# Retention in chunks of 128, V and gate as one product, sample states spread over its steps, and the last projections by token group together with the final stage

## The edit

Retention works in chunks of 128, four to a step: four score products, four state updates and a rounded copy of the state for each chunk. V and gate come from one product of 512 columns per chunk. Four samples of the head's 16 are put into each step, one step late, and the sample state is updated in place in one of six buffers; its loads are issued by SyncE four samples ahead, and its layout in memory has 512 consecutive values for each partition. The square root of the retention norm is a power on GpSimd between the two halves of the rotation of k. The last projection takes one token group at a time for all its channels, and from the second group on the final stage of the tiles of the group before stands between its products.

The added lines of the diff, cut to the core (what they replace stands in the listing above; tables, memory layout and further helpers for the samples are left out):

```diff
+        def pe_vg(pe, s, c):
+            h, g = s // 4, s % 4
+            w = W(W_RET + 2 * h + 1)
+            if g == 0 and c == 0:
+                wait_w(pe, W_RET + 2 * h + 1)
+            if c % 2 == 0:
+                pe.wait_ge(*r_prod.at(s, c // 2, 3))
+            mm8(pe, bank[c][:], lambda k: hT[:, k, g * 512 + c * 128:g * 512 + (c + 1) * 128], lambda k: w[:, k, :]).then_inc(*vg_mm.up(s, c))
+        def pe_st(pe, s, c):
+            if c == 0:
+                pe.wait_ge(*v_out.at(s, 3))
+                pe.wait_ge(*kt_out.at(s, 3))
+            elif c == 1:
+                pe.wait_ge(*rs_out.at(s))
+            else:
+                pe.wait_ge(*st_out.at(s, c - 2))
             for d in range(2):
+                ins = pe.matmul(bank[4 + c % 2][:, d * 256:(d + 1) * 256], lhsT=kdt[:, c, d * 128:(d + 1) * 128], rhs=vtm[:, c, :], start=True, stop=True)
+            ins.then_inc(*st_mm.up(s, c))
+        def pe_out(pe, s):
+            g = s % 4
+            pe.wait_ge(*qd_out.at(s))
+            for c in range(4):
+                if c % 2 == 0:
+                    pe.wait_ge(*st_out.at(s, 2 + c // 2))
+                first = g == 0 and c == 0
+                if not first:
+                    pe.wait_ge(*(st_bf.at(s, c - 1) if c > 0 else st_bf.at(s - 1, 3)))
+                o = bank[4 + c // 2][:, (c % 2) * 256:(c % 2) * 256 + 256]
+                ins = pe.matmul(o, lhsT=stm[:, c * 128:(c + 1) * 128], rhs=vtm[:, c, :], start=True, stop=first)
+                if not first:
+                    for d in range(2):
+                        ins = pe.matmul(o, lhsT=rqd[:, d * 512 + c * 128:d * 512 + (c + 1) * 128], rhs=Sbf[(4 * s + c) % 5][:, d, :], start=False, stop=d == 1)
+                if c % 2:
+                    ins.then_inc(*o_mm.up(s, c // 2))
+        def pe_sample(pe, n):
+            h, b = n // 16, n % 16
+            if b == 0:
+                pe.wait_ge(*qs_out.at(h))
+                if h > 0:
+                    pe.wait_ge(*sx_norm.at(h - 1, 1))
+            if n % 4 == 0:
+                pe.wait_ge(*kd_out.at(n // 4))
+            pe.wait_ge(*ss_bf.at(n))
+            for e in range(2):
+                o = bank[6][:, e * 128 + b * 8:e * 128 + b * 8 + 8]
+                pe.matmul(o, lhsT=vtmS[:, e * 128:(e + 1) * 128], rhs=stmS[:, b * 8:b * 8 + 8], start=True, stop=False)
+                for d in range(2):
+                    ins = pe.matmul(o, lhsT=Ssbf[n % 4][:, d, e * 128:(e + 1) * 128], rhs=rqdS[:, d * 128 + b * 8:d * 128 + b * 8 + 8], start=False, stop=d == 1)
+            ins.then_inc(*sx_mm.up(n))
+            if n % 4 > 0:
+                pe.wait_ge(*ss_new.at(n - 1))
+            elif b == 0:
+                pe.wait_ge(*kts_out.at(h))
+            else:
+                pe.wait_ge(*ot_out.at(n // 4 - 1, 1))
+            for d in range(2):
+                ins = pe.matmul(bank[7][:, d * 256:(d + 1) * 256], lhsT=kdm[n % 4][:, d * 128:(d + 1) * 128], rhs=vtmS, start=True, stop=True)
+            ins.then_inc(*sk_mm.up(n))
         def pe_ret(pe):
+            for s in range(16):
+                h, g = s // 4, s % 4
+                pe_qk(pe, s, 0, 0)
+                if s > 0:
+                    pe_st(pe, s - 1, 2)
+                if g == 1 and h > 0:
+                    pe_sss(pe, h - 1)
+                pe_qk(pe, s, 0, 1)
+                if s > 0:
+                    pe_st(pe, s - 1, 3)
+                if g == 1:
+                    pe_ssc(pe, h)
+                pe_qk(pe, s, 1, 0)
+                if g == 1:
+                    pe_skt(pe, h)
+                pe_qk(pe, s, 1, 1)
+                if s > 0:
+                    pe_out(pe, s - 1)
+                pe_vg(pe, s, 0)
+                if s > 0:
+                    pe_sample(pe, 4 * s - 4)
+                pe_vg(pe, s, 1)
+                if s > 0:
+                    pe_sample(pe, 4 * s - 3)
+                if g == 0:
+                    pe_sqk(pe, h)
+                pe_vg(pe, s, 2)
+                if s > 0:
+                    pe_sample(pe, 4 * s - 2)
+                pe_kt(pe, s)
+                pe_vg(pe, s, 3)
+                if s > 0:
+                    pe_sample(pe, 4 * s - 1)
+                if g == 0:
+                    pe_svg(pe, h)
+                pe_sc(pe, s)
+                if s > 0:
+                    pe_ot(pe, s - 1)
+                pe_st(pe, s, 0)
+                pe_st(pe, s, 1)
+        def pe_last(pe):
+            for g in range(5):
+                n = width(g)
+                for c in range(8):
+                    q = g * 8 + c
+                    w = W(W_P0 + c // 2)
+                    if g == 0 and c % 2 == 0:
+                        wait_w(pe, W_P0 + c // 2)
+                    if c == 0:
+                        pe.wait_ge(*(ot_out.at(12 + g, 1) if g < 4 else sx_ob.at(3, 1)))
+                    if q < 2:
+                        pe.wait_ge(*rg_silu.at(15, 3))
+                    else:
+                        pe.wait_ge(*y_out.at(0, q - 2))
+                    b = 2 * (q % 2)
+                    mm8(pe, bank[b][:, 0:n], lambda k: w[:, k, (c % 2) * 128:(c % 2) * 128 + 128], lambda k: ob[:, k, sl(g)]).then_inc(*y_mm.up(0, q))
+                    mm8(pe, bank[b + 1][:, 0:n], lambda k: w[:, k, 256 + (c % 2) * 128:256 + (c % 2) * 128 + 128], lambda k: hT[:, k, sl(g)]).then_inc(*gl_mm.up(0, q))
                     if g == 0:
+                        if c < 2:
+                            pe_st(pe, 15, 2 + c)
+                        if c == 2:
+                            pe_out(pe, 15)
+                        if c >= 2 and c < 6:
+                            pe_sample(pe, 58 + c)
+                        if c == 6:
+                            pe_ot(pe, 15)
+                        if c == 7:
+                            pe_sss(pe, 3)
+                    elif c % 2 and g < 4:
+                        pe_final(pe, (g - 1) * 4 + c // 2)
+            for t in range(12, NTILE):
+                pe_final(pe, t)
+        def pe_final(pe, t):
+            if t == 0:
+                wait_wo(pe, 0)
+                wait_wo(pe, 1)
+                pe.wait_ge(*ot_out.at(15, 1))
+                pe.wait_ge(*sx_norm.at(3, 1))
+            if t % 4 == 0:
+                pe.wait_ge(*merged.at(0, (t // 4) * 8 + 7))
+            for j in range(2):
+                if t >= 2:
+                    pe.wait_ge(*f_add.at(t - 2, j))
+                mm8(pe, bank[4 + 2 * (t % 2) + j][:], lambda k: mgd[:, k, t * 128:(t + 1) * 128], lambda k: wo[j][:, k, :]).then_inc(*f_mm.up(t, j))
+        def act_sample(act, n):
+            act.wait_ge(*ss_in[n % 6].at(n))
+            if n >= 4:
+                act.wait_ge(*sx_mm.at(n - 4))
+            act.copy(out=Ssbf[n % 4].rearrange("p c e -> p (c e)"), in_=Ss32[n % 6]).then_inc(*ss_bf.up(n))
+        def act_state(act, s, c):
+            if s % 4 == 3 and c == 3:
+                return
+            act.wait_ge(*st_out.at(s, c))
+            act.copy(out=Sbf[(4 * s + c + 1) % 5].rearrange("p c e -> p (c e)"), in_=S32[c % 2]).then_inc(*st_bf.up(s, c))
         def act_ret(act):
+            for s in range(16):
+                h, g = s // 4, s % 4
+                if g == 1 and h > 0:
+                    act_ssq(act, h - 1)
+                if s > 0:
                     for c in range(4):
+                        act_state(act, s - 1, c)
+                    for n in range(4 * s - 4, 4 * s):
+                        act_sample(act, n)
+                if g == 1:
+                    act.wait_ge(*kts_tr.at(h))
+                    if h > 0:
+                        act.wait_ge(*kd_out.at(4 * h - 1))
+                    act.copy(out=ktS, in_=bankh[7][:, 0:256]).then_inc(*kts_out.up(h))
+                if s > 0:
+                    act_squares(act, s - 1)
+                for c in range(3):
+                    act_vg(act, s, c)
+                act_kt(act, s)
+                act_vg(act, s, 3)
+                if g == 0:
+                    act_svg(act, h)
+                if s > 0:
+                    act_ot(act, s - 1)
+        def dve_norm(dve, s):
+            dve.wait_ge(*o_rstd.at(s))
+            if s > 0:
+                dve.wait_ge(*ot_tr.at(s - 1))
+            for c in range(4):
+                ins = dve.scalar_tensor_tensor(out=onb[:, c, :], in0=bank[4 + c // 2][:, (c % 2) * 256:(c % 2) * 256 + 256], scalar=o_rs[s % 2][:, c:c + 1],
+                                               in1=gate[(4 * s + c) % 5], op0=ALU.mult, op1=ALU.mult)
+            ins.then_inc(*o_norm.up(s))
+        def dve_sample(dve, n):
+            dve.wait_ge(*sk_mm.at(n))
+            dve.scalar_tensor_tensor(out=Ss32[n % 6], in0=Ss32[n % 6], scalar=CDS[n // 16], in1=bank[7][:], op0=ALU.mult, op1=ALU.add).then_inc(*ss_new.up(n))
         def dve_ret(dve):
+            for s in range(16):
+                h, g = s // 4, s % 4
+                if s > 0:
+                    dve_state(dve, s - 1, 2)
+                    dve_state(dve, s - 1, 3)
```

(191 more changed lines are left out.)

790 lines of the change are left out of this document (292 added, 498 removed).

## The computation

```python
def mixer_layer(x, ...):
    h = rms_norm(x, norm_g)
    (rq, rk, rv, rg, cu, cb, cc, cg, mq, mg, gl) = split(h @ w_in)
    q = rotary(rq, pos); k = rotary(rk, pos) * RET_DK ** -0.5; v = rv
    o, new_ret = retention(q, k, v, ret_state)
    o = o * rsqrt(mean(o * o) + EPS) * ret_norm_g
    y_ret = (o * silu(rg)) @ w_ret_o
    y_conv = (cb * conv * silu(cg)) @ w_conv_o        # conv3 of cc * cu
    y_mem = (softmax(mq . mem_k) . mem_v * silu(mg)) @ w_mem_o
    g_ret, g_conv, g_mem = split(sigmoid(gl + b_gate))
    return x + (g_ret * y_ret + g_conv * y_conv + g_mem * y_mem) @ w_out, new_ret, new_conv

def retention(q, k, v, S):      # per head, exact for any chunk length C
    for each chunk of C tokens:
        s = (q @ k.T) * inner                         # gamma^(i-j) for j <= i, else 0
        o = s @ v + (q @ S) * q_dec
        S = S * gamma^C + (k * k_dec).T @ v
```

## Where the time went without the edit

| | |
|---|---|
| time of the kernel, median of 2 runs | 1682.31 us (1602.79 and 1761.84) |
| profiled execution, its own time | 1610.22 us |
| its span, slowest core | 1608.7 us (cores 1566.2 to 1608.7) |
| TensorE busy | 1299.6 us, 81% |
| VectorE busy | 582.3 us, 36% |
| ScalarE busy | 462.4 us, 29% |
| GpSimd busy | 399.4 us, 25% |
| chain that ended last | TensorE 64%, VectorE 10%, ScalarE 8%, DMA 7% |
| DMA, mean rate | 85 GB/s |

### Profiler output for the unedited kernel

How to read it: one execution, slowest core, us unless ns; L and a number is a source line. 1 busy time by engine, 2 the same in 40 slices (tenths; PEclk the granted TensorE clock), 3 DMA queues, 4 the chain that set the end, 5 groups by cost and what they waited for, 6 DMA issues and landing times.

```text
span 1608.7 us, 23671 instructions; the slowest of 8 cores (1566.2 to 1608.7 us)
## 1 busy us (share of the span) xinstructions
PE 1299.6 (81%) x7930; PEld 700.3 (44%) x7930; DVE 582.3 (36%) x1057; ACT 462.4 (29%) x996; POOL 399.4 (25%) x474
## 2 busy tenths in 40 slices
PE   2899889999995888989998738855874876399984
PEld 1444444444542444434455515542552455144431
DVE  4543433321221544522133433343344335222155
ACT  5433222221222333412222322232332223222132
POOL 0122121110000101013344424343453344233300
PEclk9999988888997999999999958976996898599998
DMA  8512311114444655721210173038006401811075
GB/s 236 111 28 58 61 27 26 27 30 79 79 79 92 110 102 105 132 69 28 53 40 18 49 194 93 4 103 215 19 18 188 122 18 44 235 30 28 28 239 178
DMA packets 51970, 136.43 MB, mean 85 GB/s; under 512 B 5642, under 2 KB 25802, under 8 KB 46988
## 3 DMA queue, kind: packets, MB, share of 16 engines
q0 software_dynamic: 15200, 73.41, 24.1%
q1 hardware_dynamic: 36652, 61.52, 11.6%
HBM read 162.55 MB, written 28.98 MB: 119 GB/s over the span
## 4 chain that ended last, share of the span: by engine, by line
PE 64%; DVE 10%; issue 8%; ACT 8%; DMA 7%; POOL 2%; DVEq 1%; ACTq 0%; SPq 0%; POOLq 0%
PE bank L339 56%; DMA work<-sret 5%; ACT work L937 2%; ACT work L949 1%; DVE work L1207 1%; DVE work L1223 1%; POOL work L1420 1%; DMA nmv<-work 1%; ACT work L895 1%; DVE work L1171 1%; PE bank L690 1%; DVE work L1170 1%; PE bank L671 1%; DMA work<-xp 1%; PE bank L576 1%
## 5 line engine op out<-in xcount | busy, mean ns | idle before, releaser
L339 PE MATMUL bank<-hT,w 128*128 128x512 bf16 (+1 forms) x3520 | 725.3, 362 | 28.2 <-ACT work L859 26.2
L339 PEld LDWEIGHTS bank<-hT,w 128*128 128x128 bf16 x3520 | 327.0, 102 | 383.5 <-issue 129.8
L339 PE MATMUL bank<-ob,w 128*128 128x512 bf16 (+1 forms) x960 | 203.9, 357 | 4.6 <-DVE work L1244 3.8
L339 PE MATMUL bank<-w,hT 128*128 128x256 bf16 x1088 | 140.5, 292 | 34.6 <-DVE work L1173 33.7
L845 ACT ACTIVATE work<-bank,hbg 128x512 f32<-128x512 f32 (+1 forms) x120 | 74.8, 623 | 282.5 <-PE bank L339 282.5
L339 PEld LDWEIGHTS bank<-w,hT 128*128 128x128 bf16 x1088 | 112.4, 105 | 61.2 <-issue 38.8
L339 PEld LDWEIGHTS bank<-ob,w 128*128 128x128 bf16 x960 | 88.7, 100 | 101.5 <-issue 22.8
L1358 POOL TENSOR_TENSOR mgd<-work,mgd 128x512 bf16<-128x512 f32 (+1 forms) x80 | 79.9, 1007 | 172.5 <-DVE work L1081 172.5
L1081 DVE SCALAR_TENSOR_TENSOR work<-work,bank 128x512 f32<-128x512 f32 (+1 forms) x80 | 47.4, 607 | 194.9 <-ACT work L845 194.9
L1321 POOL TENSOR_TENSOR ob<-work 128x512 bf16<-128x512 f32 (+1 forms) x40 | 44.2, 1104 | 229.7 <-DVE work L1042 146.5
L732 PE MATMUL bank<-work 128*128 128x8 bf16 x256 | 16.3, 169 | 94.9 <-ACT work L963 82.0
(11 more groups left out here) (154 smaller groups left out, 1375.4 us busy)
## 6 DMA issues: line engine op xcount, KB each, us to landing
w<-wb POOLq DMA_DIRECT2D x38, 1024.0 KB, 10.6
work<-xp SPq DMA_DIRECT2D x32, 512.0 KB, 5.2
work<-sret POOLq DMA_DIRECT2D x64, 256.0 KB, 5.4
nrs<-work SPq DMA_DIRECT2D x64, 256.0 KB, 5.4
work<-cmk POOLq DMA_DIRECT2D x16, 512.0 KB, 12.2
work<-cmv POOLq DMA_DIRECT2D x16, 512.0 KB, 6.7
yp<-work SPq DMA_DIRECT2D x16, 512.0 KB, 3.7
work<-c_cos SPq DMA_DIRECT2D x16, 256.0 KB, 3.0
```

The lines of the kernel that those rows point to most:

```text
L339: ins = pe.matmul(out, lhsT=lhs(k), rhs=rhs(k), start=k == 0, stop=k == 7)
```

## Expected

TensorE was taken as the longest engine but not kept busy, waiting in sample phases; from 1590 us, 165 to 170 us off retention and 15 us off the final stage, together about 180, gave 1410 us, range 1360 to 1470.

## On the chip

Change in run time: -5.1%.

The changed kernel took 1527.86 us (median of 11 runs), the kernel before 1604.3 us (median of 10). The ratio is 0.949 with a 95% interval of 0.940 to 0.958: faster by 5%, about 80 us, where 180 us had been forecast.

A forecast was written before the change was run, and what follows sets the result against it.

The forecast's parts named there:

- The four sample phases, 176 us, go: Retention: loading states four ahead and placing four samples in each step removes the four sample phases, 4 x 44 = 176 us.
- 24.5 to 25.5 us a step, retention near 410 us: Retention: a step with samples placed in it takes 24.5 to 25.5 us, so retention nears 410 us, 165 to 170 less.
- VectorE, ScalarE and GpSimd have about 13 us of work each in a step, so none becomes the bound: Retention steps: these engines get more, smaller instructions, about 13 us each by the sizes seen, and none becomes the bound.
- GpSimd's root may hold the first sample back for some 3 us: Retention steps: GpSimd's root between its rotations may delay the normalization and the first sample by some 3 us.
- In the final stage 15 us go: Final stage: interleaving removes VectorE plus hand-over time per tile, 17 x 0.86 = 15 us; a short drain stays.
- The fuller engine is granted less clock: Retention, part of the strongest contrary case: fuller TensorE gets less clock; whole case about 1620 us, slower by over 2% 0.02.
- strongest way to the other side: Retention: chained steps stall TensorE and its clock falls, about 1620 us; within 2% 0.03, slower by over 2% 0.02.
- the steps chain up by 10 us each: Retention, same contrary case: steps chain through GpSimd and in-order queues, stalling TensorE about 10 us more in each of 16.

The follow-up runs named there:

- all three edits: Changed kernel with sample root on ScalarE and VectorE, first sample updated before the normalization, second weight load two steps later: 1382.52 us, ratio 0.871 to the kernel before.

## Review

### Why the prediction was wrong

The forecast was 1410 us, from 1590; measured were 1528 us, against 1604. The main cause of the gap is one operation that the forecast never priced: the inverse root of the sample norm as a power on GpSimd, 128x128 values, 20.7 us each, four times. With the root on ScalarE and VectorE instead (0.37 and 0.94 us) the changed kernel took 1461 us, and the same power put alone into the kernel before made that 4.6% slower, 72 us in retention.

**"The four sample phases, 176 us, go": right.** TensorE's waits for the casts of loaded states, 82 us before, are 0.6 us in the changed trace.

**"24.5 to 25.5 us a step, retention near 410 us": the ordinary step was right, the sum was not.** Two steps in the trace last 24.2 and 25.5 us, and with the root moved off GpSimd retention takes 406 us, though the first step of a head, 29 to 30 us, is longer than forecast. As changed it takes 470 us: three powers inside it cost 64 us.

**"VectorE, ScalarE and GpSimd have about 13 us of work each in a step, so none becomes the bound": the step that failed.** GpSimd's work was summed over what every step does, and "GpSimd's root" meant the prompt's, four columns in 1.04 us, forecast as a delay of some 3 us. For an ordinary step the sum holds: in one of 24 us VectorE is busy 12.5, ScalarE 11.6 and GpSimd 10.3 us. The sample root stands in every fourth step only and has 128 columns: the step that holds it takes 48.4 us, with GpSimd busy 33.7 us in it, and 26.8 us with the root moved. The trace of the kernel before had the 1.0 us of the small one in its chain, and the large one stood in the full diff as a power of 128x128 values. From the trace afterwards the cost goes by column: (20.74 - 1.04) / 124 = 0.16 us, while a multiplication of the same shape in the same place took 0.40 us. The Trainium skill, "GPSIMD Engine Reference", section 3.1, gives about 2.6 cycles an element for a plain two-input operation; at the 1.2 GHz of that section an estimate of 0.28 us for 128 columns. The multiplication's 0.40 us lies 0.12 us above that estimate, which leaves dispatch out; the power took about fifty times the measured multiplication, so a rate for plain arithmetic does not carry over to it.

Why 20.7 us of GpSimd became 20.7 us of everything: the queues are in order. In GpSimd's the expansion of the sample keys and the next rotation stand behind the power. VectorE waits for its result (88.7 us in all) with the sample scores behind that, and TensorE waits 76.8 us for those scores' mask before the key transposes. TensorE was busy 1 of 25 us there, at a granted clock of 0.50 (1.2 GHz) in the idle stretch, and the eight products after it took 3.43 us in place of 1.73. Whether another order on VectorE and GpSimd would have hidden the power was not tested.

**"GpSimd's root may hold the first sample back for some 3 us": right, and inside the 25 us.** TensorE's wait there was 51 us in 15 steps, 3.4 us each. It was avoidable: with VectorE updating the first sample before it normalizes, the shortest core ended 40 us earlier. The forecast took this stall as given. With this order, the root moved and one weight load later, an ordinary step took 20.7 us and the whole kernel 1383 us.

**"In the final stage 15 us go": wrong.** The last stage went from 208 to 222 us. The interleaving itself works: the chain has 122 us of products back to back. But some 4 us of TensorE's work of the last retention step moved into it (184 for 180 us busy), the fourth power costs 18 us, and five tiles still drain at the end, at 5.0 us each in the chain where the kernel before took 4.5. With the root on ScalarE it is still 217 us, since a wait of 11 us for the output weights, whose load must wait for the last sample stores, comes out from behind the power. The term left out was what the new place of the stage has to wait for. The 29 us between +14 and -15 are met by an estimate from these rows: 18 us of the power, 4 us of moved work, and 7 us of the five tiles, which save nothing (5 x 0.86) and take 0.5 us more each. Apart from the power, no part of it was tested alone.

**The transfers at head boundaries were not in the forecast.** Two weight loads of 1 MB each are issued 6 us apart among the sample stores, and a store issued 0.8 us after the first of them took 13.7 us to land where the median is 2.5, with a load of 8.1 us waiting for it. The Trainium skill, "DMA: Bandwidth & Descriptors", section "Issuing engines are not separate DMA queues", says that transfers started by different engines run on the same 16 DMA engines and interleave; the trace agrees: the loads are issued by GpSimd and the stores by SyncE, and the store was held up all the same. In the chain the two are 22 us, but the step in which the load landed was only 4.6 us longer than the same step on a core without them (33.7 and 29.1 us). Moving one load two steps on gave 6 us by the shortest cores, no more than that number varies, so they were a small part.

**"The fuller engine is granted less clock", part of the strongest way to the other side: it went the other way.** The mean granted clock in retention was 0.82 before, 0.86 changed, 0.93 with the root moved and 0.98 with all three edits, as the stretches at 0.50 in which TensorE idles went away. Moving the root raised the clock without changing TensorE's busy time (339 us), so it gave back its waits and no more; with all three edits the busy time fell to 321 us, as it did to 322 with the first sample's update moved ahead alone. Nor did the steps chain up by 10 us each.

On cores without loss of clock the books close: 180 us off 1566 would be 1386, and the changed kernel's took 1479.5 us, 93.5 more. Retention fell from 566 to 470, by 96 us where 165 to 170 had been forecast; of these 70 missing us the three powers explain 64. The last stage misses 29 (+14 for -15), and the stages ahead of retention ended 4 us earlier. The gap of the medians, 1528 to 1410, is 24 us larger: 14 are the starting value, 1604 for 1590, and the other 10 are that the median lies 48 us above this core's span, and 38 us in the kernel before, which was not traced.

### What to carry to other kernels

Give each instruction of a diff that is not plain arithmetic a price of its own, also those that run once in every fourth step; a sum over the ordinary step does not see them. In an in-order queue ask what stands behind the odd instruction, not how busy the engine is: GpSimd at 29% busy set 70 us of the time. Judge a transfer in the chain by how much longer the step around it gets, not by its own length. And when a wait is taken away, look for the transfer that it had hidden.

### What the runs showed of the hardware

- GpSimd's power costs 0.16 us a column of 128 float values: 20.74 us for 128 columns, 1.04 us for 4, 0.58 us for 1; a multiplication of 128 columns took 0.40 us.
- The square root of the same 128x128 values took 0.37 us on ScalarE, the reciprocal on VectorE 0.94 us.
- In stretches in which TensorE idled its granted clock was 0.50 (18 us without a product under the power); the mean of retention rose from 0.82 to 0.98 as they went away, with TensorE busy in 321 of 351 us at the end, all eight cores at work.
- A store of 256 KB issued 0.8 us after a weight load of 1 MB landed in 13.7 us, where the median is 2.5.
